# GLA outputs with tokens on partitions and row-wise norm, rope turned inside product tiles two tiles on, the scores' 1/8 folded into q

**Trace summary.** How to read it: one execution, slowest core, us unless ns; L and a number is a source line. 1 busy time by engine, 2 the same in 40 slices (tenths; PEclk the granted TensorE clock), 3 DMA queues, 4 the chain that set the end, 5 groups by cost and what they waited for, 6 DMA issues and landing times. The chain is left out here.

```text
span 2636.8 us, 37017 instructions
## 1 busy us (share of the span) xinstructions
PE 2313.7 (88%) x15383; PEld 2121.1 (80%) x15383; DVE 925.2 (35%) x1838; ACT 666.6 (25%) x1252; POOL 324.3 (12%) x276
## 2 busy tenths in 40 slices
PE   5996889996778889975999859999999999999598
PEld 5995778885567777945888749999999999999476
DVE  4204660002578755245337641111111111112354
ACT  3211221112545455224323210010000110012254
POOL 0111121212033411000000000000100100001100
PEclk9998999998878888657999869999999999999799
DMA  3213332213000010017322167687776876774321
GB/s 129 97 61 110 123 126 80 82 56 142 13 13 13 16 62 13 13 28 230 109 98 96 64 239 267 240 285 247 231 272 238 282 257 224 265 262 150 88 80 60
DMA packets 177296, 359.99 MB, mean 137 GB/s; under 512 B 11121, under 2 KB 52721, under 8 KB 174833
## 3 DMA queue, kind: packets, MB, share of 16 engines
q1 hardware_dynamic: 156224, 280.75, 30.3%
q0 software_dynamic: 20912, 76.95, 9.4%
HBM read 298.03 MB, written 59.64 MB: 136 GB/s over the span
## 5 line engine op out<-in xcount | busy, mean ns | idle before, releaser
L1899 PE MATMUL ps<-e_x,e_raw 128*128 128x160 f32 x4096 | 562.9, 300 | 1.0 <-DVE e_x L2031 1.0
L1899 PEld LDWEIGHTS ps<-e_x,e_raw 128*128 128x128 f32 x4096 | 558.8, 190 | 1.4 <-DVE e_x L2031 1.4
L1899 PE MATMUL ps<-e_h,e_raw 128*128 128x160 f32 x2048 | 292.7, 299 | 0.0
L1899 PEld LDWEIGHTS ps<-e_h,e_raw 128*128 128x128 f32 x2048 | 281.6, 190 | 0.0
L1203 DVE TENSOR_REDUCE a_stat<-ps 128x1 f32<-128x1024 f32 (+1 forms) x80 | 85.0, 1063 | 386.5 <-PE ps L907 386.4
L1986 ACT ACTIVATE aff_hidden<-ps 128x160 f32<-128x160 f32 x128 | 38.9, 304 | 522.2 <-PE ps L1899 522.2
L926 PEld LDWEIGHTS ps<-v_tok,a_ptr 128*128 128x128 f32 x1088 | 139.5, 206 | 30.4 <-ACT a_ptr L1041 19.6
L926 PE MATMUL ps<-v_tok,a_ptr 128*128 128x64 f32 x1088 | 148.5, 292 | 12.6 <-ACT a_at L1049 6.4
L593 PE MATMUL ps<-act_hi,w_hi 128*128 128x512 f32 (+1 forms) x600 | 152.2, 362 | 7.5 <-PEq L251 7.5
L916 PE MATMUL ps<-ident,a_p 128*128 128x128 f32 x544 | 99.0, 335 | 63.5 <-ACT a_p L1034 63.4
L593 PE MATMUL ps<-act_lo,w_hi 128*128 128x512 f32 (+1 forms) x600 | 151.2, 360 | 0.0
(11 more groups left out here) (306 smaller groups left out, 3804.5 us busy)
## 6 DMA issues: line engine op xcount, KB each, us to landing
e_raw<-in_w_gate_e SPq DMA_DIRECT2D x32, 2048.0 KB, 8.1
e_raw<-in_w_up_e SPq DMA_DIRECT2D x32, 2048.0 KB, 12.3
e_raw<-in_w_down_e SPq DMA_DIRECT2D x32, 2048.0 KB, 9.1
w_raw<-in_w_blk SPq DMA_DIRECT2D x18, 1024.0 KB, 4.9
fm_scratch<-fm_out POOLq DMA_DIRECT2D x25, 640.0 KB, 3.2
early<-fm_scratch SPq DMA_DIRECT2D x80, 128.0 KB, 3.9
tm_scratch<-tm_out POOLq DMA_DIRECT2D x50, 128.0 KB, 2.0
n_x<-in_x SPq DMA_DIRECT2D x10, 512.0 KB, 3.6
```

The lines of the kernel that those rows point to most:

```text
L1899: last = pe.matmul(ps[:, bank, 0:CAP], raw[slot][:, k, part * P:(part + 1) * P], src[:, k, :], start=(k == 0), stop=(k == KT - 1))
```

**Timings so far.**

| | us |
|---|---|
| median of 3 runs | 2629.57 (2619.59 to 2638.2) |
| the profiled execution's own time | 2638.64 |
| its span, first to last instruction | 2636.8 |

**Reference program.**

```python
h = rms_norm(x, g_mix); proj = h @ w_in          # q, k, v; GLA's lq, lk, lv, lr and gates; branch gates
# attention: 8 query heads, 2 key heads, head width 64
q = rope(rms_norm(q, q_norm)); k = rope(rms_norm(k, k_norm))
o_attn = softmax(q @ k.T * 64 ** -0.5) @ v       # per head, within each group of tokens
# GLA (gated linear attention), both directions, 4 heads, key width 64, value width 128, chunks of 64 tokens
o = A @ v + (q * exp(b)) @ S                     # A: within a chunk, S: running state of 64 x 128 per head
o = rms_norm(o_f + o_b, gla_norm) * silu(r)      # the norm is over the 128 values of one head and one token
merged = sigmoid(gate_a) * (o_attn @ w_attn_up) + sigmoid(gate_l) * (o @ w_gla_up)
x = x + merged @ w_out                           # then 16 experts, a gated embedding and a last norm
```

**Modification.**

1. **Stage 2, order.** q and k of token tile t are turned in product tile t + 2 instead of t + 1, k's turn in the middle of that tile's matmuls (after half of its 8 steps) instead of at its end. The token tiles are taken in the order 2 to 9, 0, 1 (`ROPED`). SP's loads for rope tile n are issued two tiles earlier in its own order, the first two before the first weight block; the ten gain loads become one (`qk_norm`, joined on the host).
2. **q stays.** `q2` lives through stages 2 and 3. The last two token tiles turned (0 and 1) are not stored and reloaded, and TensorE doesn't wait for q in the first two query tiles.
3. **The 1/8.** It is applied when q's halves are made, so `exp` has no scale and the product with the row maximum (L1205) goes.
4. **GLA's outputs.** `out_mm` swaps its operands: tokens are on partitions. The within-chunk matmul keeps its size; a state term has 64 x 64 weights and 128 moving columns, where it had 64 x 128 and 64. The norm is then along a row: ScalarE squares each head's 128 x 128 block with a sum of its own (8 for a pair of tiles instead of one of 1024 columns, four due at +1 and four at +1.5). L880, L1178 and L889 go. VectorE scales by the root (`normalise_heads`), TensorE turns the four heads of a tile (`turn_final`, four transposes), and one VectorE step multiplies by the gain and silu(r) on the way out of PSUM. Due times move from 68.5 + a to 66 + a.

```diff
+ROPED = [*range(2, NT), 0, 1]
 stage 2, walk:
             for n, (j, half) in enumerate(tiles):
-                if 1 <= n <= NT:
-                    turn_q(n - 1)
+                if 2 <= n <= NT + 1:
+                    turn_q(n - 2)
                 if half == 0 and j + 1 < BLOCKS:
                     split(nth(TM_BLOCKS + j + 1))
                 if n < NT:
                     rope(n, n % 2, n // 2)
+                if 2 <= n <= NT + 1:
+                    turn_k(n - 2)
                 fm(n, nth(TM_BLOCKS + j), half)
-                if 1 <= n <= NT:
-                    turn_k(n - 1)
 stage 2, SP:
-            for h in range(HEADS):
-                sp.dma_start(gain[:, h, :], io["q_norm"].partition_broadcast(P)).then_inc(s_const, 16)
-            for h in range(KV_HEADS):
-                sp.dma_start(gain[:, HEADS + h, :], io["k_norm"].partition_broadcast(P)).then_inc(s_const, 16)
-            walk(lambda blk: ring.load(sp, blk), skip, rope, skip, skip)
+            rope(0)
+            sp.dma_start(gain[:, :, :].rearrange("p h d -> p (h d)"), io["qk_norm"].partition_broadcast(P)).then_inc(s_const, 16)
+            rope(1)
+            walk(lambda blk: ring.load(sp, blk), skip, lambda n, *_: rope(n + 2) if n + 2 < NT else None, skip, skip)
 stage 2, TensorE, in fm:
                 for k in range(KT):
+                    if k == KT // 2 and 2 <= n <= NT + 1:
+                        turn_k(n - 2)
 stage 2, GpSimd: turn_q(t) returns without a store for the last two t
 stage 2, q's halves:
-                    act.activation(q2[:, t % 2, 4 * part:4 * part + 4, :], turned(part), ACT.Copy).then_inc(hi_done, 1)
+                    act.activation(q2[:, t % 2, 4 * part:4 * part + 4, :], turned(part), ACT.Copy, scale=SCALE).then_inc(hi_done, 1)
-                    dve.tensor_tensor(at, turned(part)[rows], at.bitcast(F32), ALU.subtract).then_inc(lo_done, 1)
+                    dve.scalar_tensor_tensor(at, turned(part)[rows], SCALE, at.bitcast(F32), ALU.mult, ALU.subtract).then_inc(lo_done, 1)
 stage 3, attention:
-                if h == 0:
-                    pe.wait_ge(q_in[t % 2], 16 * (t // 2 + 1))
+                if h == 0 and t >= 2:
+                    pe.wait_ge(q_in[t % 2], 16 * (t // 2))
-                act.wait_ge(A["bias_done"], u + 1)
+                act.wait_ge(A["max_done"], u + 1)
-                act.activation(p[...], ps_s[...], ACT.Exp, bias=st[:, u % 2, 1:2], scale=SCALE,
+                act.activation(p[...], ps_s[...], ACT.Exp, bias=st[:, u % 2, 0:1],
-                dve.wait_ge(A["max_done"], u + 1)
-                dve.tensor_scalar(s[:, 1:2], s[:, 0:1], SCALE, None, ALU.mult).then_inc(A["bias_done"], 1)
-            load_q(0)
-            load_q(1)
 stage 3, due times:
-        ss_at = lambda n: two_out(n) + 1.5
-        rt_at = lambda b: ss_at((BATCH, TWOS)[b] - 1) + 1
-        final_at = lambda a: two_out(TWOS - 1) + 1.5 + a
+        rt_at = lambda b: two_out((BATCH, TWOS)[b] - 1) + 2
+        final_at = lambda a: rt_at(0) + 1 + a
 stage 3, TensorE:
-                    terms = [(d, j) for j in range(2) for d in range(2) if j in chunks_of(d)]
+                    terms = [(d, j) for d in range(2) for j in range(2) if 2 * a + j not in FIRSTS[d]]
-                        pe.matmul(slot(B0 + h % 2, pair, h), v[:, a, h * DV:(h + 1) * DV], att[:, a, h, :], ...)
+                        pe.matmul(slot(B0 + h % 2, pair, h), att[:, a, h, :], v[:, a, h * DV:(h + 1) * DV], ...)
-                            last = pe.matmul(slot(...)[:, j * CHUNK:(j + 1) * CHUNK], state[d][rows, c, h // 2, :],
-                                             (ql[1], kl_[1])[d][rows, h // 2, t], ...)
+                            last = pe.matmul(slot(...)[j * CHUNK:(j + 1) * CHUNK, :], (ql[1], kl_[1])[d][rows, h // 2, t],
+                                             state[d][rows, c, h // 2, :], ...)
-                def ss_mm(n): ...        def spread_mm(a): ...
+                def turn_final(a):
+                    pe.wait_ge(S["norm_done"], a + 1)
+                    pe.wait_ge(S["final"], a)
+                    for h in range(GLA_H):
+                        last = pe.transpose(ps[:, B2, h * P:(h + 1) * P], out[:, a, h, :], core.ident[:, :])
+                    last.then_inc(S["ft_tr"], 1)
 stage 3, ScalarE:
-                    act.activation(sq[:, 2 * n:2 * n + 2, :, :], out[:, 2 * n:2 * n + 2, :, :], ACT.Square).then_inc(S["sq_done"], 1)
+                    for i, (a, h) in enumerate(TWO):
+                        if i == 4:
+                            yield two_out(n) + 1.5
+                        col = (2 * n + a) * GLA_H + h
+                        last = act.activation(squares[:, 2 * n + a, h, :], out[:, 2 * n + a, h, :], ACT.Square, accum_out=stat[:, 0, col:col + 1])
+                    last.then_inc(S["sq_done"], 1)
 stage 3, VectorE:
-                def diagonal(a): ...
+                def normalise_heads(a):
+                    dve.tensor_tensor(out[:, a, :, :], out[:, a, :, :],
+                                      stat[:, 3, a * GLA_H:(a + 1) * GLA_H].unsqueeze(2).broadcast_to((P, GLA_H, P)), ALU.mult
+                                      ).then_inc(S["norm_done"], 1)
                 def final(a):
-                    dve.scalar_tensor_tensor(to, to, gain[:, 0:1], ps[:, B0 + a % 2, :], ALU.mult, ALU.mult).then_inc(S["bc_read"], 1)
-                    dve.tensor_tensor(out[:, a, :, :], out[:, a, :, :], r[:, :, a * P:(a + 1) * P], ALU.mult).then_inc(S["final"], 1)
+                    dve.scalar_tensor_tensor(gated[:, a, :, :], ps[:, B2, :].rearrange("p (h t) -> p h t", h=GLA_H), gain[:, 0:1],
+                                             r[:, :, a * P:(a + 1) * P], ALU.mult, ALU.mult).then_inc(S["final"], 1)
-                items += [(final_at(a) - 0.25, diagonal, a) for a in range(PAIRS)]
-                items += [(final_at(a) + 0.5, final, a) for a in range(PAIRS)]
+                items += [(final_at(a) - 0.5, normalise_heads, a) for a in range(PAIRS)]
+                items += [(final_at(a) + 0.25, final, a) for a in range(PAIRS)]
```

More of the change, by code:

```diff
@@ L476, in _, with rope @@
         def _(sp):
-            def rope(t, b, use):
+            def rope(n):
+                b, use, t = n % 2, n // 2, ROPED[n]
                 sp.wait_ge(out_done[b], use)
@@ L675, in stage_attention_beside_gla @@
         mask = sb("g_mask", [P, len(LEVELS) + 1, P], I32)
-        ones = sb("g_ones", [P, P])
         gain = sb("g_gain", [P, 1])
@@ L690, in stage_attention_beside_gla @@
         kt = [diff[d].rearrange("p h t -> p (h t)").rearrange("p (a h c) -> p a h c", a=PAIRS, h=HP) for d in range(2)]
-        ps_ss = ps[:, 7, 0:PAIRS * GLA_H]
         by_pair = lambda x: whole(x).rearrange("p (a h c) -> p a h c", a=PAIRS, h=GLA_H)
-        out, sq = by_pair(both), by_pair(turns[0])
-        diag = [whole(bcum)[:, b * 512:(b + 1) * 512] for b in range(2)]
+        out, gated = by_pair(both), by_pair(turns[0])
+        squares = by_pair(bcum)
         flat = lambda a: a.rearrange("p h t -> p (h t)")
@@ L855, in out_mm @@
                     a = 2 * n + pair
-                    chunks_of = lambda d: [j for j in range(2) if 2 * a + j not in FIRSTS[d]]
-                    terms = [(d, j) for j in range(2) for d in range(2) if j in chunks_of(d)]
+                    terms = [(d, j) for d in range(2) for j in range(2) if 2 * a + j not in FIRSTS[d]]
                     for h in (2 * hp, 2 * hp + 1):
-                        pe.matmul(slot(B0 + h % 2, pair, h), v[:, a, h * DV:(h + 1) * DV], att[:, a, h, :], start=True, stop=False,
+                        pe.matmul(slot(B0 + h % 2, pair, h), att[:, a, h, :], v[:, a, h * DV:(h + 1) * DV], start=True, stop=False,
                                   skip_group_check=True)
@@ L865, in out_mm @@
                             rows = slice((h % 2) * DK, (h % 2 + 1) * DK)
-                            last = pe.matmul(slot(B0 + h % 2, pair, h)[:, j * CHUNK:(j + 1) * CHUNK], state[d][rows, c, h // 2, :],
-                                             (ql[1], kl_[1])[d][rows, h // 2, t], start=False, stop=(i == len(terms) - 1),
+                            last = pe.matmul(slot(B0 + h % 2, pair, h)[j * CHUNK:(j + 1) * CHUNK, :], (ql[1], kl_[1])[d][rows, h // 2, t],
+                                             state[d][rows, c, h // 2, :], start=False, stop=(d, j) == max(x for x in terms if x[1] == j),
                                              skip_group_check=True)
@@ L870, in out_mm @@
                         last.then_inc(S["out_mm"], 1)
[L872 to L889 removed]
+                def turn_final(a):
[4 more added lines that the diff above has]
+                    last.then_inc(S["ft_tr"], 1)
                 items = [(out_at(n, m), out_mm, (n, m)) for n in range(TWOS) for m in range(4)]
[L892 to L893 removed]
+                items += [(final_at(a), turn_final, (a,)) for a in range(PAIRS)]
                 for hook, emit, args in sorted(items, key=lambda item: item[0]):
```

(4 more changed lines are left out.)

75 lines of the change are left out of this document (25 added, 50 removed).

**Effect.** Faster: a run takes 3.1% less time than it did.

The changed kernel takes 2546.58 us (median of 4 runs, 2542.85 to 2547.06) against 2624.58 for the kernel before (2618.45 to 2638.2, 4 runs): a ratio of 0.9693, 95% interval 0.965 to 0.9736. Forecast were 2540 us and a range of 2515 to 2588. The profiled execution took 2546.76 us, its span is 2544.9; the forecast sum for it was 2548.6. A second set of runs of the same kernel gave 2540.1 and a ratio of 0.9662 (0.9597 to 0.9726). The total is right; what follows asks whether the steps are.

The account below looks back on a forecast made before the run. TensorE, busy 88% of the span, was taken as the bound: its work, waits and half clock. Terms summed to -90 us, 2548.6 against the profiled 2638.64; that execution being 9.1 above the median, forecast 2540 us, range 2515 to 2588.

Parts of the forecast that it names:

- First rope tile: Stage 2: TensorE's wait for the first rope tile goes, -17.5 us, and the half clock behind it, -1.95.
- nine waits: Stage 2: TensorE's nine 2.0 us waits before q's turns, for k's low part, go: -18.0 us.
- late next: Stage 2: k's low part ends 1.1 us late in tiles 2, 4, 6 and 8: +4.4 us, bounds 0 and 16.
- Rival 1: Stage 2: weight block lands 3 us later than reckoned, four tiles end 4 us late: +12, 2552 us; chance 0.11.
- The bias: Stage 3: without L1205 before exp, 22 units that wait for exp gain 0.19 us each: -4.2 us, bound 15.
- Sums by ones: Stage 3, where TensorE is the bound: the 40 matmuls of L880 go, all of it counts: -13.9 us.
- state terms: GLA outputs: 144 terms with swapped operands at 0.076 us for 0.130 at full clock; -12.1 us at clock 0.72.
- rival 3: GLA outputs: moving columns set a state term's cost, so the gain of 12 becomes a loss: 2581 us; chance 0.10.
- Spreads and turns: Last ten units: ten spreads and waits for diagonals go (-35.3), 40 transposes come (+8): -27 us, bounds -13 and -30.
- squares: ScalarE, GLA outputs: 40 small steps for five, hidden except at the last pair: +5 us, bounds 0 and +13.6.
- Rival 2: Last third: ScalarE and the exp chain bound; 14 of the 27 lost and 9 more of squares: 2563 us; chance 0.12.
- Rival 4: Stage 3, 618 to 1036 us: granted clock falls from 0.83; at 0.60 +130 us, 2670 us; chance 0.04.

Follow-up runs that it names:

- early block: Changed kernel with SP asking for each weight block one tile earlier, ahead of the rope tile's loads: 2534.53 us, ratio 0.962 to the kernel before.
- the link: Changed kernel with one VectorE step of one column put back between row maximum and exp: 2542.07 us, ratio 0.9631 to the kernel before.
- the order's run: Changed kernel with the state terms in the old order, both directions of one chunk, then of the other: 2544.94 us, ratio 0.9657.
- the run with the scaling first: Changed kernel with the last turns over two PSUM banks and VectorE's scaling due 0.3 of a unit earlier: 2533.57 us, ratio 0.962.
- the GLA part: Kernel before with only the change's edits of the GLA outputs: 2582.18 us, ratio 0.9788 to the kernel before.

**Why the prediction was right, point by point.**

**First rope tile, -19.45; nine waits, -18.0; late next, +4.4.** Forecast -33.1, measured -25.3 in the product tiles. The first two are as forecast: neither wait is in the trace, nor the half clock behind the first. What failed is the step "late next", and it is the one clear miss. It priced all four late tiles by the steady state (1.1 us each, about right for three) and did not carry the start through: it had rope tile 1 done by 226, where it was 231.9. The prediction let rope tile 0 take a collision, but not the wait of its root behind the rounding of a weight block on ScalarE. Counted from tile 2's start it reckoned with -4.4 for that, 225.4. So 6.5 us late there, 1.5 more for the issues in front of the block (3.7 us of them, from 231.92 to 235.62, where 2.2 were reckoned) and TensorE's coming 1.0 sooner make a block that is asked for 9 us late, and a wait in tile 2 of 10.2 us for 1.1. Rival 1 was this mechanism, put into all four tiles with 4 us each; it struck once with 10.2, inside the bound of 16 for four. The early block shows it: -11.8 us for the move of those loads. Here the trace agrees with the Trainium skill (SBUF — State Buffer, "Who interferes with whom"), where a VectorE step with two inputs in SBUF contends with a GpSimd step that reads SBUF: 10 columns took 4.35 us beside the subtraction and 0.17 without it.

**Loads and stores of q, -4.8.** Measured -5.1 (13.4 to 8.3).

**The bias, -4.2.** The price of a wait was right, 0.19, and the count wrong: some ten waits have it and not 22, so about 2 us, which no median here can tell from 0. The rest of the link's 12 us on ScalarE is slack, because the long waits end with a GLA step of VectorE that stands in front of the row maximum.

**Sums by ones, -13.9; state terms, -12.1.** Forecast together -26. Put back one at a time they cost 15 (an estimate, scaled up from 9.0 for 24 of 40) and 12.4. The prices at a mixed clock were right, though for a reason that the prediction had only half: the half clock is not a condition of the stretch in which work is more dear, it went with the work. The whole phase shrank by 31.2, and its half clock from 47 to 3 us. The remaining 4 us are not taken apart; that some of the half clock depends on both together is likely and not shown. 0.075 us a term settles rival 3; the reason given against it (four quarters, by the order) fell with the order's run. What stands in its place is the width of the weights: 0.136 us with 128 columns of weights and 0.075 with 64, at 128 moving columns both. The rule that the prediction took from the Trainium skill is only half of that section (TensorE: Matmul & The Clock Gate, "Back-to-back issue gap"): for a stream of weight loads and matmuls the section says that both set the spacing, and with that these rows agree.

**Spreads and turns, -27; squares, +5.** Forecast -22, measured -26.2 in the last eleven units. The squares cost 0.8, not 5: mis-sized, their value was near the lower bound. With 0.8 for them the forecast would be -26.2 to the digit, a coincidence in part, since the turns of the first pairs fall into the output phase. The earlier due times are a part of this gain that was not run alone. The sign that was asked for, a last-ten unit of 3 to 3.5 us, was missed a little: five of the last eleven take 3.69 (the mean is 3.3), for the scaling still comes up to 1.1 us late. Rival 2 did not come: the waits for exp did not grow. It comes in part once the scaling is no longer late (2.0 to 4.2 us in the run with the scaling first).

**The sum.** In the output phase and the last units the GLA part gave 9 us more than forecast (-57.4 against -48); stage 2 gave 8 less, and the bias 2. Units 0 to 57 came out 2.6 us longer, though a gain was forecast, and the stages behind, untouched, 6.6 us shorter. So the total of -90 against a measured -91.9 in the profiled spans is as close as it is because these cancel, and that is luck. By the medians the change gave 78.0 us in one set of runs and 97.7 in the other, on either side of the 90. For the stages behind, two runs of the kernel before differ by 3.1 there, and nothing here says that the change caused it. Rival 4 did not come: the granted clock of units 0 to 57 is 0.81 in this trace, 0.84 in the second, against 0.83.

**What to carry to other kernels.**

When a handover is moved to an earlier or later tile, follow each in-order queue through the first two tiles by itself, ScalarE's and SP's included; the steady state had three of four late tiles about right and missed 9 of 13 us. A step taken out of a chain gains only where that chain is what a wait consists of: look at what stands in front of it on its engine before counting waits (here some ten of 22 had the step in them). And once the waits of a stretch are few, one-column matmuls, or matmuls on half of the array, can cost more than their own time, as the clock may fall with them (9.0 us for 5.4, and 12.4 for 7.9): price them by putting them back.

**What the runs showed of the hardware.**

In the output phase the half clock went from 47 to 3 us, although TensorE is busy for 93% of it now (55.77 of 59.7) and was for 97% before (91.1 of 93.7 in the earlier trace rows). So it was not idleness that the half clock followed here; the two kinds of matmul that were taken away bring back 14 us (the old shape) and 10 us (24 sums) of it each. What of these matmuls the clock follows is not shown. In the last eleven units, too, the clock did not follow the share of idle time: it was 0.62 with TensorE idle for 27% and 0.88 with 29%. Matmuls of 64 x 64 weights with 128 moving columns come every 0.075 us and 64 x 128 weights with 64 columns every 0.130, whatever the order of the terms: the same multiplications in 0.58 of the time. With 64 x 128 weights and 128 moving columns, twice the multiplications, it is 0.136. At full clock these times go with the width of the weights and hardly with the moving columns.
